# Down product of small experts with both activation halves in one stationary tile; last sums and norm on twelve loads and ScalarE's statistics

## The chip, the cores and the metric

The program runs on one core of one Trainium2 chip. Its time is device time in microseconds for one execution. Three executions of the kernel before took 1718.29, 1720.52 and 1721.14 us (median 1720.52). A further execution was recorded by the hardware profiler; it took 1708.54 us, and its span, from the first to the last recorded instruction, is 1706.7 us.

## The reference

One layer of a decoder runs for 256 prompt rows and 64 sample rows with the same weights: three groups of heads (convolution, sparse attention, retention), a projection and a layer norm. Then comes the part that matters here, a mixture of 32 experts of which each row takes 4, and the last norm. All of it is float32.

```python
def expert_block(args):
    xblk, e = args
    hu = jnp.dot(xblk, w_up[e]) + b_up[e]
    g = jnp.minimum(hu[:, 0::2], SWIGLU_LIMIT)
    u = jnp.clip(hu[:, 1::2], -SWIGLU_LIMIT, SWIGLU_LIMIT)
    act = (u + 1.0) * g * jax.nn.sigmoid(SWIGLU_ALPHA * g)
    return jnp.dot(act, w_down[e]) + b_down[e]
...
yb = lax.map(expert_block, (xb, block_e)).reshape(R, D)
out = jnp.zeros((N + 1, D), jnp.float32).at[row_tok].add(yb.astype(jnp.float32) * row_gate[:, None])
...
y = layer_norm(DEEPNORM_ALPHA * h + ffn + ple, ln2_g, ln2_b)
```

`w_up[e]` is 1024 x 2048 and `w_down[e]` 1024 x 1024: 12 MiB of weights for an expert, which have to be read from memory once.

## The kernel before

Up to about 490 us the kernel does attention, retention, the first norm and the routing. From there to about 1650 us it streams the experts; the rest gathers the results and norms them.

**An item** is one expert with up to 128 of its rows. Weights arrive as chunks of 128 x 2048 floats (1 MiB): 8 for the up product, 4 for the down product, `PER = 12` to an item, in a ring of six buffers `chunk_in`. SyncE issues the load of a chunk when the sixth chunk before it has been used up (`lo_ready`). TensorE multiplies at full speed in a format with a short mantissa (fp32r), so each operand is split. ScalarE copies a chunk into `w_hi`, rounded (line 1205, `part`), VectorE subtracts it from the chunk into `w_lo` (line 1743, `low`). Both are rings of three; ScalarE may write the next chunk into a place only when TensorE has released it (`chunk_used`). The program runs each engine's list of instructions in order; engines meet at semaphores.

**Rows.** `gather` fetches an item's rows, TensorE turns them (`turn_x`), ScalarE rounds them (`rows_copy`, line 1163) and VectorE takes the rest (`rows_low`, lines 1752 and 1755). A table of flags, `is_many`, computed on the chip, tells whether an expert has more than 64 rows. For one with at most 64 the rounded rows and the rests lie side by side in one tile of 128 columns, so that the up product needs two passes (8 matmuls to a chunk) and not three (12 matmuls). The sums then stand in two halves of 64 rows that have to be added: when TensorE turns the hidden rows back (`turn_hidden`, 32 matmuls of 64 columns), its moving matrix `turner`, set by VectorE for each item (`set_turner`, line 1758), holds the identity twice, so that the turn also adds. With more than 64 rows it is turned in two halves, one after the other through the same two banks of PSUM.

**Hidden.** VectorE adds the bias and clips (`hidden_rows`, lines 1771 to 1791), ScalarE takes the sigmoid (`squash`, line 1192, always 128 rows wide), VectorE multiplies (line 1799), ScalarE rounds (`hidden_high`, line 1196, always 128 wide), VectorE takes the rest (`hidden_low`, line 1806). The down product of every item has three passes: high by `w_hi`, low by `w_hi`, high by `w_lo`, 12 matmuls to a chunk. ScalarE copies the result out of PSUM (`result_copy`, line 1188) and GpSimd scatters it to `y_dram` (line 1942).

**Order.** In item i TensorE runs turn(i), up product(i+1), turn of the rows of i+2, down product(i). VectorE and ScalarE run through the twelve chunks as parts 0 to 11; parts 8 to 11 are the chunks of the down product, parts 0 to 7 those of the up product. Parts 0 to 2 stand ahead of the hidden rows, part 3 and the rest behind.

**End.** SyncE loads the four chosen results of each row back (lines 524 to 527), VectorE adds them with their gates (line 1871) and norms each tile of rows: two BN_STATS, an aggregate, a root on ScalarE, a reciprocal, and three passes over 1024 columns (lines 1282, 1873, 1874). GpSimd stores the tile (line 1966). Three tiles follow one another on VectorE.

## Time and profile before

| | us |
|---|---|
| median of three runs | 1720.52 |
| profiled execution | 1708.54 |
| its span | 1706.7 |
| PE busy | 1470.8 (86%) |
| VectorE (DVE) busy | 1289.7 (76%) |
| ScalarE (ACT) busy | 1007.1 (59%) |
| `w_lo` of a chunk, 384 times | 2.287 each |
| `w_hi` of a chunk, 376 times under line 1205 | 1.917 each |

The shares are means over stages that differ: in the attention stage other things count than in the stream of experts. The stream is read item by item: the time from one item's start of the sigmoid on ScalarE to the next one's is the item's period. Busy times of one engine may overlap a little where an instruction begins before the one before has ended. A number in brackets behind a row of the timeline is idle time ahead of it, and the arrow names what ended it.

### The profile page before, as it was taken

To read this page: it belongs to the slowest core of one execution; us is meant where nothing else is said; L and a number is where in the kernel's file an instruction comes from. 1 tells how busy PE (TensorE), PEld (TensorE's weight loads), DVE (VectorE), ACT (ScalarE), POOL (GpSimd) and SP (SyncE) were. 2 spreads that over 40 slices of the span, in tenths; PEclk is the share of its full clock that TensorE was granted. 3 is DMA by queue.
4 is the path that set the end of the run, shared out by engine and by line. 5 is a ranking of instruction groups with operands and counts; after the bars stand their busy time and mean duration, and the time that the engine had idled before them with its cause. 6 is when DMAs were issued, how large, how long until landed. Compare 5 with 4: busy or idle time off the path is not lost.

```text
span 1706.7 us, 22653 instructions
## 1 busy us (share of the span) xinstructions
PE 1470.8 (86%) x6949; PEld 1136.5 (67%) x6950; DVE 1289.7 (76%) x1327; ACT 1007.1 (59%) x878; POOL 306.2 (18%) x416
## 2 busy tenths in 40 slices
PE   6983677899989999999999999999998999999950
PEld 4761566554447777777777777777887778778740
DVE  0246564764568899999799999999878997998836
ACT  0111323510147788887688888788756876887620
POOL 5303988800300100010000100100000010000000
PEclk9995787769888999999899999999988999999875
DMA  9984353151348999999799999999977998899742
GB/s 354 359 244 142 91 203 142 28 192 53 134 189 328 350 387 390 384 393 382 261 384 383 390 384 388 384 383 393 362 271 273 389 393 321 327 391 366 272 148 71
DMA packets 123930, 498.52 MB, mean 292 GB/s; under 512 B 20977, under 2 KB 46146, under 8 KB 89618
## 3 DMA queue, kind: packets, MB, share of 16 engines
q1 hardware_dynamic: 103122, 454.56, 70.4%
q0 software_dynamic: 14768, 29.16, 4.9%
q10 hardware_dynamic: 5984, 14.11, 2.4%
q8 instruction: 28, 0.46, 0.1%
q14 instruction: 28, 0.23, 0.0%
HBM read 499.43 MB, written 26.25 MB: 308 GB/s over the span
## 4 chain that ended last, share of the span: by engine, by line
PE 50%; DVE 18%; issue 13%; ACT 8%; SPq 6%; DMA 5%; DVEq 1%; ACTq 0%; POOL 0%; POOLq 0%
PE psum L533 47%; DVE w_lo L1743 9%; ACT w_hi L1205 5%; SPq L388 4%; PE psum L536 3%; DMA arena<-in_w_up 3%; DMA early<-in_pages 1%; DVE arena L1799 1%; DVE arena L1871 1%; DVE arena L1262 1%; DVE arena L1390 1%; DVE arena L1389 1%; DVE arena L1291 1%; ACT arena L1183 1%; SPq L385 1%
## 5 line engine op out<-in xcount | busy, mean ns | idle before, releaser
L1743 DVE TENSOR_TENSOR w_lo<-arena,w_hi 128x2048 fp32r<-128x2048 f32 x384 | 860.9, 2287 | 53.1 <-ACT w_hi L1205 48.8
L1205 ACT ACTIVATE w_hi<-arena 128x2048 fp32r<-128x2048 f32 x376 | 715.3, 1917 | 235.0 <-PE psum L533 234.4
L533 PE MATMUL psum<-w_hi,x_split 128*128 128x512 f32 x2208 | 580.8, 398 | 11.2 <-DVE x_split L1806 6.1
L533 PEld LDWEIGHTS psum<-w_hi,x_split 128*128 128x128 f32 x2208 | 416.8, 191 | 98.7 <-issue 8.5
L533 PE MATMUL psum<-w_lo,x_split 128*128 128x512 f32 x1536 | 432.8, 404 | 49.6 <-DVE w_lo L1743 44.9
L533 PE MATMUL psum<-arena 128*128 128x64 f32 (+10 forms) x2258 | 398.5, 352 | 50.9 <-DMA arena<-in_w_in 17.0
L533 PEld LDWEIGHTS psum<-arena 128*128 128x128 f32 (+4 forms) x2258 | 316.9, 207 | 134.3 <-issue 76.6
L533 PEld LDWEIGHTS psum<-w_lo,x_split 128*128 128x128 f32 x1536 | 282.4, 191 | 155.0 <-DVE w_lo L1743 101.8
L1942 POOL DMA_INDIRECT y_dram<-y_part,arena x32 | 49.9, 1559 | 1044.0 <-ACT y_part L1188 952.4
L536 PE MATMUL psum<-arena 128*128 128x128 f32 (+4 forms) x501 | 80.2, 312 | 66.5 <-ACT arena L1067 28.9
L536 PEld LDWEIGHTS psum<-arena 128*128 128x128 f32 (+4 forms) x501 | 66.0, 158 | 81.3 <-issue 37.3
L1291 DVE TENSOR_REDUCE arena<-early 128x32 f32<-128x2048 f32 x16 | 35.8, 2281 | 109.4 <-DMA early<-in_pages 109.4
L1898 POOL TENSOR_SCALAR arena<-arena,conv_w 128x256 f32<-128x256 f32 (+1 forms) x120 | 84.5, 704 | 11.8
L1899 POOL TENSOR_TENSOR arena<-arena 128x256 f32<-128x256 f32 (+1 forms) x120 | 68.6, 572 | 10.0
L1183 ACT ACTIVATE arena<-psum 128x512 f32<-128x512 f32 x128 | 65.4, 596 | 4.5 <-PE psum L533 3.9
L533 PE MATMUL psum<-early,arena 128*128 128x512 f32 (+1 forms) x152 | 65.5, 634 | 0.0
L1035 ACT ACTIVATE arena<-psum 128x320 f32<-128x320 f32 x23 | 10.1, 437 | 91.2 <-PE psum L533 90.5
L1936 POOL DMA_INDIRECT arena<-h_dram,arena x32 | 39.0, 1219 | 69.2 <-PE psum L536 55.6
L1262 DVE COPY arena<-psum 128x128 f32<-128x128 f32 (+5 forms) x62 | 26.2, 435 | 32.7 <-PE psum L536 21.1
L533 PEld LDWEIGHTS psum<-early,arena 128*128 128x128 f32 (+1 forms) x152 | 25.0, 178 | 37.5 <-issue 37.4
L1755 DVE TENSOR_TENSOR x_split<-psum,x_split 128x512 fp32r<-128x512 f32 x27 | 18.7, 692 | 38.0 <-ACT x_split L1163 36.9
L1019 ACT ACTIVATE arena<-psum 128x512 f32<-128x512 f32 (+6 forms) x32 | 15.9, 517 | 52.0 <-PE psum L536 51.9
(216 smaller groups left out, 758.8 us busy)
## 6 DMA issues: line engine op xcount, KB each, us to landing
arena<-in_w_up SPq DMA_DIRECT2D x256, 1024.0 KB, 7.3
arena<-in_w_down SPq DMA_DIRECT2D x128, 1024.0 KB, 6.9
early<-in_pages SPq DMA_DIRECT2D x160, 128.0 KB, 2.6
arena<-in_w_in ACTq DMA_DIRECT2D x23, 512.0 KB, 7.3
arena<-in_pages POOLq DMA_DIRECT2D x32, 128.0 KB, 7.9
early<-in_pages POOLq DMA_DIRECT2D x32, 128.0 KB, 6.6
arena<-in_pages SPq DMA_DIRECT2D x32, 128.0 KB, 2.2
early<-in_w_plg SPq DMA_DIRECT2D x1, 4096.0 KB, 14.7
```

The lines of the kernel that those rows point to most:

```text
L388: eng.dma_start(dst[:, bass.ds(k * 1024 + n * 256, 256)], A["pages"][bass.ds(page, 1), :, part * 256:part * 256 + 256].rearrange("a p n -> ...
L533: return TE.matmul(out, lhsT, rhs, start=start, stop=stop, skip_group_check=True)
L536: return TE.transpose(out, in_, ident[0:in_.shape[0], 0:in_.shape[0]])
L1183: SE.activation(hu[0:CAP, n * 512:n * 512 + 512], psum[0:CAP, n, :], ACT.Copy).then_inc(hu_ready, 1)
L1205: SE.activation(w_hi[:, (8 + t) % 3], chunk_in[(8 + t) % 6], ACT.Copy).then_inc(hi_ready, 1)
L1262: last = VE.tensor_copy(dst, src)
L1291: last = VE.tensor_reduce(cm[:, b, kind].rearrange("p (a b) -> p a b", b=2), cmp_slot[:, b % 2, :, kind].rearrange("p a (b s) -> p a b s", ...
L1743: VE.tensor_tensor(w_lo[:, at], chunk_in[buf], w_hi[:, at].bitcast(f32), SUB).then_inc(lo_ready, 1)
L1898: seen(GE.tensor_scalar(tmp, src(t), conv_w[:, k, t:t + 1], None, MUL))
L1899: seen(GE.tensor_tensor(dst, dst, tmp, ADD))
L1936: pool.indirect_dma_start(out=xg, out_offset=None, in_=h_dram, in_offset=bass.IndirectOffsetOnAxis(ap=slots[:, i, 0:1].bitcast(u32), axis= ...
L1942: pool.indirect_dma_start(out=y_dram, out_offset=bass.IndirectOffsetOnAxis(ap=slots[:, i, 1:2].bitcast(u32), axis=0), in_=y_rows, in_offse ...
```

## The change

1. For experts with at most 64 rows `hidden_low` writes the rests beside the rounded values into `act_hi`, and the down product has two passes, 8 matmuls to a chunk. Upper and lower half of the result in PSUM have to be added: ScalarE copies the lower half to `y_low` (`result_copy`), VectorE adds the upper half (`result_sum`, 64 x 1024, new) and only then may GpSimd scatter. Sigmoid and rounding on ScalarE are 64 wide for them. Experts with more than 64 rows keep three passes; their result is copied in two instructions.
2. `turner` goes; a constant `folder` (the identity twice) takes its place, and the second half of a large expert is turned into banks 4 and 5, which wait for the result of the item before (`y_ready`) instead of for VectorE's reading of the first half.
3. On VectorE `rows_low` moves from between parts 9 and 10 to between parts 10 and 11.
4. The results at the end come in twelve loads of one choice each. ScalarE takes the mean (a Copy with an accumulated sum) and the squared distance (a Square with an accumulated sum) of each row; VectorE norms in two passes and does the sums of the second tile before the norm of the first, those of the third before the norm of the second.

```diff
-            def turn_half(rhs, inc):
+            def turn_half(rhs, to):
...
+                        last = mm(psum[:, to + s, j * HALF:(j + 1) * HALF], cols, rhs, True, True)
+                return last
...
                 with pe.If(many_slots > 0):
-                    turn_half(turner, 1)
-                    pe.wait_ge(turned_read, i * 2 + 1)
-                    turn_half(ident[:, HALF:CAP], 1)
+                    turn_half(ident[:, 0:HALF], 6).then_inc(hu_turned, 1)
+                    if not begin:
+                        pe.wait_ge(y_ready, i)
+                    turn_half(ident[:, HALF:CAP], 4).then_inc(hu_turned, 1)
                 with pe.If(many_slots < 1):
-                    turn_half(turner, 2)
+                    turn_half(folder, 6).then_inc(hu_turned, 2)
...
-            def down_product(i, s, first):
+            def down_product(i, s, first, many_slots):
...
+                with pe.If(many_slots > 0):
+                    product(((act_hi, w_hi), (act_lo, w_hi), (act_hi, w_lo)))
+                with pe.If(many_slots < 1):
+                    product(((act_hi, w_hi), (act_hi, w_lo)))
...
-            def result_copy(i, used):
-                act.wait_ge(chunk_used, used + 3)
-                act.wait_ge(y_sent, i * 16 + 16)
-                SE.activation(y_rows.rearrange("p (c n) -> p c n", c=2), psum[:, 4:6, :], ACT.Copy).then_inc(y_ready, 1)
+            def result_copy(i, used, many_slots):
+                with act.If(many_slots > 0):
+                    act.wait_ge(chunk_used, used + 3)
+                    act.wait_ge(y_sent, i * 16 + 16)
+                    SE.activation(y_rows[:, 0:512], psum[:, 4, :], ACT.Copy).then_inc(y_half, 1)
+                    SE.activation(y_rows[:, 512:D], psum[:, 5, :], ACT.Copy).then_inc(y_ready, 1)
+                with act.If(many_slots < 1):
+                    act.wait_ge(chunk_used, used + 3)
+                    act.wait_ge(y_sent, i * 16 + 16)
+                    SE.activation(y_low.rearrange("p (c n) -> p c n", c=2), psum[HALF:CAP, 4:6, :], ACT.Copy).then_inc(y_half, 1)
...
-            def set_turner(i):
...
+                with dve.If(many_slots < 1):
+                    dve.wait_ge(act_hi_ready, i + 1)
+                    VE.tensor_tensor(act_hi[:, :, HALF:], act_sb[:, :, 0:HALF], act_hi[:, :, 0:HALF].bitcast(f32), SUB).then_inc(act_lo_ready, 1)
+
+            def result_sum(i, many_slots):
+                with dve.If(many_slots < 1):
+                    dve.wait_ge(y_half, i + 1)
+                    VE.tensor_tensor(y_rows[0:HALF].rearrange("p (c n) -> p c n", c=2), psum[0:HALF, 4:6, :],
+                                     y_low.rearrange("p (c n) -> p c n", c=2), ADD).then_inc(y_ready, 1)
...
                 for t in range(3):
                     part(t)
+                if not begin:
+                    result_sum(i - 1, is_many(i - 1))
                 hidden_rows(i, e, here)
...
-                for t in range(5, 8):
+                for t in range(5, 11):
                     part(t)
-                set_turner(i + 1)
-                part(8)
-                part(9)
                 if end < NE - 1:
                     rows_low(i + 2, is_many(i + 2))
-                part(10)
                 part(11)
...
+            rows = y_dram.rearrange("(t k) d -> t k d", k=TOPK)
+            for m in range(3):
+                for k in range(TOPK):
+                    sp.dma_start(y_tok[m][k], rows[m * 128:m * 128 + MT[m], k]).then_inc(y_here[m * TOPK + k], 16)
...
+                SE.activation(spare, acc[0:M, m], ACT.Copy, scale=-1.0 / D, accum_out=mean).then_inc(y_mean, 1)
+                SE.activation(spare, acc[0:M, m], ACT.Square, bias=mean, accum_out=y_sq[0:M, m:m + 1]).then_inc(square_ready, 1)
+                SE.activation(y_std[0:M, m:m + 1], y_sq[0:M, m:m + 1], ACT.Sqrt).then_inc(std2_ready, 1)
...
+                tail(VE.reciprocal(v, v))
+                tail(VE.scalar_tensor_tensor(out=a, in0=a, scalar=y_mu[0:M, m:m + 1], in1=ln2[0:M, 0], op0=ADD, op1=MUL))
+                VE.scalar_tensor_tensor(out=a, in0=a, scalar=v, in1=ln2[0:M, 1], op0=MUL, op1=ADD).then_inc(y_out, 1)
+            weigh_choices(0)
+            weigh_choices(1)
+            spread_of(0)
+            norm_rows(0)
+            weigh_choices(2)
+            spread_of(1)
+            norm_rows(1)
+            spread_of(2)
+            norm_rows(2)
```

How the change moves instructions is shown at three places of the first item of the stream. The first is on VectorE, from part 5 to part 11. Before: parts 5 to 7, the turner, parts 8 and 9, `rows_low` in its two forms, parts 10 and 11 (the trailing x2).

```order
L1743 TENSOR_TENSOR w_lo<-arena,w_hi 128x2048 [waits hi_ready] x3
L1758 SCALAR_TENSOR_TENSOR arena<-arena 128x64
L1743 TENSOR_TENSOR w_lo<-arena,w_hi 128x2048 [waits hi_ready] x2
L1746 TENSOR_LOAD page_ids
L1746 ISA x2
L1750 COMPARE_AND_BRANCH
L1752 TENSOR_TENSOR x_split<-psum,x_split 128x1024 [waits xhi_ready]
L1750 UNCONDITIONAL_BRANCH
L1753 COMPARE_AND_BRANCH
L1755 TENSOR_TENSOR x_split<-psum,x_split 128x8x64 [waits xhi_ready]
L1753 UNCONDITIONAL_BRANCH
L1743 TENSOR_TENSOR w_lo<-arena,w_hi 128x2048 [waits hi_ready] x2
```

Now, at the same place (`L1783` is the `w_lo` subtraction, `L1792` and `L1795` are `rows_low`):

```order
L1783 TENSOR_TENSOR w_lo<-arena,w_hi 128x2048 [waits hi_ready] x6
L1786 TENSOR_LOAD page_ids
L1786 ISA x2
L1790 COMPARE_AND_BRANCH
L1792 TENSOR_TENSOR x_split<-psum,x_split 128x1024 [waits xhi_ready]
L1790 UNCONDITIONAL_BRANCH
L1793 COMPARE_AND_BRANCH
L1795 TENSOR_TENSOR x_split<-psum,x_split 128x8x64 [waits xhi_ready]
L1793 UNCONDITIONAL_BRANCH
L1783 TENSOR_TENSOR w_lo<-arena,w_hi 128x2048 [waits hi_ready]
```

The turner is gone and part 10 stands ahead of `rows_low`. The second place is on VectorE in the loop over the experts, between part 2 and the hidden rows, now (`L1849` is `result_sum`, `L1807` the first instruction of the hidden rows; before, the branch to the hidden rows followed part 2 at once):

```order
L1783 TENSOR_TENSOR w_lo<-arena,w_hi 128x2048 [waits hi_ready]
L1786 ISA
L1786 TENSOR_LOAD page_ids
L1786 ISA x2
L1847 COMPARE_AND_BRANCH
L1849 TENSOR_TENSOR y_part<-psum,y_part 64x1024 [waits y_half]
L1847 UNCONDITIONAL_BRANCH
L1820 COMPARE_AND_BRANCH
```

A load of the flag of the item before, a branch and the sum were put between. The third place is on TensorE, the last chunk of the three-pass down product and the two-pass form behind it, which is new (`L969` and `L971` choose between them):

```order
L535 MATMUL psum<-w_hi,x_split 128x512 x8
L535 MATMUL psum<-w_lo,x_split 128x512 x4
L969 UNCONDITIONAL_BRANCH
L971 COMPARE_AND_BRANCH
L535 MATMUL psum<-w_hi,x_split 128x512 x4
L535 MATMUL psum<-w_lo,x_split 128x512 x4
L535 MATMUL psum<-w_hi,x_split 128x512 x4
L535 MATMUL psum<-w_lo,x_split 128x512 x4
L535 MATMUL psum<-w_hi,x_split 128x512 x4
L535 MATMUL psum<-w_lo,x_split 128x512 x4
L535 MATMUL psum<-w_hi,x_split 128x512 x4
L535 MATMUL psum<-w_lo,x_split 128x512 x4
```

A chunk of the two-pass form has 4 matmuls by `w_hi` and 4 by `w_lo`; nothing stands between the chunks but their waits.

## Rows read from the trace of the kernel before

**Rows 1.** Busy time of the engines in two stretches of the stream (header first).

```profile
core 0: us, PE busy (x) PEld busy (x) DVE busy (x) ACT busy (x) POOL busy (x), PEclk, DMA share, GB/s
891.99:925.14 33.15, 31.37 (x154) 25.23 (x153) 31.25 (x22) 28.10 (x21) 2.81 (x2) 1.00 0.99 393
...
1226.00:1259.00 33.00, 30.83 (x152) 27.20 (x151) 20.86 (x19) 16.71 (x14) 3.06 (x2) 0.84 0.67 261
```

**Rows 2.** Timeline (start, us, engine, line, operation): sigmoid of items 8 to 11.

```profile
796.78 1.04 ACT L1192 ACTIVATE arena<-arena 128x1024 f32<-128x1024 f32 x1
...
843.49 1.05 ACT L1192 ACTIVATE arena<-arena 128x1024 f32<-128x1024 f32 x1
...
877.49 1.04 ACT L1192 ACTIVATE arena<-arena 128x1024 f32<-128x1024 f32 x1
...
910.64 1.04 ACT L1192 ACTIVATE arena<-arena 128x1024 f32<-128x1024 f32 x1
```

**Rows 3.** Timeline, one period of small experts, from the down product on.

```profile
863.29 11.09 DVE L1743 TENSOR_TENSOR w_lo<-arena,w_hi 128x2048 fp32r<-128x2048 f32 x5
...
864.41 1.98 PE L533 MATMUL psum<-w_hi,x_split 128*128 128x512 f32 x8
...
867.13 1.98 PE L533 MATMUL psum<-w_hi,x_split 128*128 128x512 f32 x8
...
875.67 1.92 ACT L1205 ACTIVATE w_hi<-arena 128x2048 fp32r<-128x2048 f32 x1 [2.79 <-PE psum L533]
...
877.62 2.29 DVE L1743 TENSOR_TENSOR w_lo<-arena,w_hi 128x2048 fp32r<-128x2048 f32 x1 [0.48 <-ACT w_hi L1205]
...
892.95 1.94 ACT L1205 ACTIVATE w_hi<-arena 128x2048 fp32r<-128x2048 f32 x1
...
895.83 0.69 DVE L1755 TENSOR_TENSOR x_split<-psum,x_split 128x512 fp32r<-128x512 f32 x1 [1.09 <-ACT x_split L1163]
```

**Rows 4.** DMA queues, stretch 1000 to 1033.2 us: packets, MB, share of 16 engines.

```profile
q1 hardware_dynamic: 2244, 12.62, 98.1%
```

**Rows 5.** Groups by line: count, busy us, mean ns, idle before.

```profile
L1755 DVE TENSOR_TENSOR x_split<-psum,x_split 128x512 fp32r<-128x512 f32 x27 | 18.7, 692 | 38.0 <-ACT x_split L1163 36.9 <-issue 1.1
...
L1871 DVE SCALAR_TENSOR_TENSOR arena<-arena 128x1024 f32<-128x1024 f32 (+1 forms) x12 | 15.4, 1281 | 17.5 <-DMA arena<-y_dram 17.2
...
L1758 DVE SCALAR_TENSOR_TENSOR arena<-arena 128x64 f32<-128x64 f32 x32 | 9.0, 281 | 0.0
...
L1752 DVE TENSOR_TENSOR x_split<-psum,x_split 128x1024 fp32r<-128x1024 f32 x5 | 6.1, 1225 | 7.0 <-ACT x_split L1163 7.0
```

**Rows 6.** Timeline around the turns of two large experts.

```profile
818.13 0.69 DVE L1755 TENSOR_TENSOR x_split<-psum,x_split 128x512 fp32r<-128x512 f32 x1 [2.61 <-ACT x_split L1163]
...
825.57 3.87 PE L533 MATMUL psum<-arena 128*128 128x64 f32 x32
...
829.92 0.68 DVE L1771 TENSOR_TENSOR arena<-psum,arena 128x512 f32<-128x512 f32 x1
...
1289.15 1.00 ACT L1188 ACTIVATE y_part<-psum 128x1024 f32<-128x1024 f32 x1
...
1292.83 7.09 PE L533 MATMUL psum<-arena 128*128 128x64 f32 x32 [1.82 <-DVE arena L1772]
```

**Rows 7.** Timeline from the last item's down product to the last norm.

```profile
1635.54 3.75 PE L533 MATMUL psum<-w_hi,x_split 128*128 128x512 f32 x8 [6.12 <-DVE x_split L1806]
...
1649.07 1.02 ACT L1188 ACTIVATE y_part<-psum 128x1024 f32<-128x1024 f32 x1 [6.21 <-PE psum L533]
...
1654.19 0.36 SPq L524 DMA_DIRECT2D arena<-y_dram  x1
...
1662.37 5.25 DVE L1871 SCALAR_TENSOR_TENSOR arena<-arena 128x1024 f32<-128x1024 f32 x4 [17.18 <-DMA arena<-y_dram]
...
1673.23 5.24 DVE L1871 SCALAR_TENSOR_TENSOR arena<-arena 128x1024 f32<-128x1024 f32 x4
...
1693.68 1.22 DVE L1874 TENSOR_TENSOR arena<-arena 64x1024 f32<-64x1024 f32 x1
```

More of the change, by code:

```diff
@@ L291, in build @@
         stats2, mv2, rstd2 = ec.take(2, 6), ec.take(2), ec.take(1)
-        turner, turn_fold, few, many_f = ec.take(HALF), ec.take(HALF), ec.take(NI + 8), ec.take(NI + 8)
+        y_sum, y_mu, y_sq, y_std = ec.take(3), ec.take(3), ec.take(3), ec.take(3)
+        folder, many_f = ec.take(HALF), ec.take(NI + 8)
         ln2 = split(hu, (2, D))
@@ L948, in up_product, with product @@
                     product(((x_hi, w_hi), (x_hi, w_lo)))
[L950 removed]
+            def down_product(i, s, first, many_slots):
                 pe.wait_ge(act_hi_ready, i + 1)
                 pe.wait_ge(act_lo_ready, i + 1)
[L953 to L962 removed]
+                def product(passes):
+                    for q in range(4):
+                        at = (first + q) % 3
+                        pe.wait_ge(hi_ready, s + (q + 1))
+                        for n_pass, (x, w) in enumerate(passes):
+                            if w is w_lo:
+                                pe.wait_ge(lo_ready, s + (q + 1))
+                            for a, c in ((0, 0), (0, 1), (1, 0), (1, 1)):
+                                last = mm(psum[0:CAP, 4 + c, :], x[:, 2 * q + a], w[:, at, a * D + c * 512:a * D + c * 512 + 512],
+                                          q == 0 and n_pass == 0 and a == 0, q == 3 and n_pass == len(passes) - 1 and a == 1)
+                        last.then_inc(chunk_used, 1)
+                with pe.If(many_slots > 0):
+                    product(((act_hi, w_hi), (act_lo, w_hi), (act_hi, w_lo)))
+                with pe.If(many_slots < 1):
+                    product(((act_hi, w_hi), (act_hi, w_lo)))
             def is_many(i):
@@ L967, in item @@
             def item(i, begin, end):
[L968 removed]
+                here = is_many(i)
+                turn_hidden(i, here, i + 1 if end == NE else i + 2, begin)
                 if end < NE:
@@ L1735, in _ @@
             VE.memset(gg, 0.0)
+            VE.memset(act_sb, 0.0)
+            dve.wait_ge(rows_out, 16 * 13)
+            VE.memset(y_rows[HALF:CAP], 0.0)
             VE.memset(act_lo.bitcast(f32), 0.0)
@@ L1755, in rows_low @@
                     VE.tensor_tensor(x_hi[:, :, HALF:], turned[:, :, 0:HALF], x_hi[:, :, 0:HALF].bitcast(f32), SUB).then_inc(xlo_ready, 1)
-            def set_turner(i):
-                VE.scalar_tensor_tensor(out=turner, in0=turn_fold, scalar=few[:, bass.ds(i, 1)], in1=ident[:, 0:HALF], op0=MUL, op1=ADD)\
-                    .then_inc(turner_ready, 1)
             LINKS = 5
@@ L1765, in hidden_rows, with half @@
                 bias = bup[:, bass.ds(e, 1)].rearrange("p a (s j) -> p (a s) j", s=2)
-                sums = [psum[:, 6 + s, :].rearrange("p (j n) -> p j n", j=8) for s in range(2)]
-                def half(cols, turned, bank_read, g_done, weight, at):
+                def half(cols, at_bank, turned, bank_read, g_done, weight, at):
                     dve.wait_ge(hu_turned, i * 2 + turned)
+                    sums = [psum[:, at_bank + s, :].rearrange("p (j n) -> p j n", j=8) for s in range(2)]
                     g, u = gg[:, :, cols], uu[:, :, cols]
@@ L1822, in item @@
                     part(3)
+                    result_sum(i, here)
                     return
```

130 lines of the change are left out of this document (65 added, 65 removed).

## The prediction

> **What bounds the kernel now.** I read the page's slices first: the stream of experts takes about 1160 of 1707 us, so its period counts most. The busy times by stretch come next [rows 1]. In a period of an expert with few rows three things are nearly full at once: TensorE 31.37 of 33.15 us, VectorE 31.25, and the DMA engines with a share of 0.99. The starts of the sigmoid give the periods [rows 2]: 877.49 to 910.64 is a period between two small experts, 33.15; 796.78 to 843.49, with a large expert in it, is 46.71; the one behind it, 34.04. The groups by line count 27 small and 5 large experts [rows 5]. From their places, 17 periods lie between two small experts, 5 hold a large one, 4 lie ahead of a large one, 4 behind one, and one is the first.
>
> The timeline of one such period shows the handshake [rows 3]. A chunk of the down product takes TensorE 864.41 to 867.13, 2.72 us for 12 matmuls, 0.227 each. VectorE makes a `w_lo` in 11.09/5 = 2.22 us. So TensorE holds the down product back and VectorE the up product. VectorE is idle 33.15 - 31.25 = 1.90 us: 1.09 ahead of `rows_low`, 0.48 ahead of part 3, and 0.33 in small pieces. The 0.48 goes back to ScalarE, which itself had waited 2.79 us for TensorE to release the buffer. The weight queue is busy for 98.1% of the time [rows 4]. This leaves the small period little room: it cannot fall below 0.99 x 33.15 = 32.8 us while the DMA engines move the same bytes at the same rate.
>
> The timelines around the turns of large experts [rows 6] and of the tail [rows 7] I read last. Both show waits that nothing covers: 1.82 us between the two halves of a turn, 17.18 us ahead of the first sum.
>
> **The change part by part.** The terms are made against the profiled execution, 1708.54 us, which lies 12.0 below the median of 1720.52; I carry the difference over to the median.
>
> *Small period, 17 times.* TensorE loses 4 x 4 matmuls, 16 x 0.227 = 3.6 us, and falls to 27.7: it no longer bounds. VectorE loses the turner, 0.28, and gains `result_sum` [rows 5]. This form is not in the trace. Below it lies half the elements out of PSUM, 0.69 (L1755); above it the sum of the tail, 1.28 (L1871); nearest is L1752, which also reads 1024 elements of PSUM with a second operand: 1.22. That is the value I take. It should wait for nothing: ScalarE's copy of the lower half may start when TensorE ends, which is earlier than now, while VectorE first does parts 0 to 2. `rows_low` behind part 10 finds its rows copied, so the 1.09 goes; part 10 moves up to 895.83 - 1.09 = 894.74 and its `w_hi` is there at 892.95 + 1.94 = 894.89, so 0.15 comes in its place [rows 3]. The 0.48 goes because TensorE releases the buffer earlier; the 0.33 stays. VectorE then needs 31.25 - 0.28 + 1.22 + 0.33 + 0.15 = 32.67, just below the DMA's 32.8. I take 32.9, since two engines near their limits rarely meet without a loss: -0.25 x 17 = **-4.3**. Bounds: 32.0 (12.58 MB at 393 GB/s, if the share of 0.99 still holds gaps), and 33.15 and a little more, if waits of 0.5 come back.
>
> *Ahead of a large expert, 4 times.* The large expert's up product has three passes and TensorE bounds it. It is reached 4 matmuls earlier behind the last `w_lo`, 0.9, and the 0.25 is added: -1.2 x 4 = **-4.8**.
>
> *A large expert behind a small one, 4 times.* Before its turn VectorE waited 2.61 us for the copied rows [rows 6]. Now part 10 comes first and waits only for its `w_hi`. The second half of the turn no longer waits for VectorE's two reads (0.68 each from 829.92) but for the sum of the item before, which stands at the same place of VectorE's list and takes 1.22: no difference. So what part 10 gains is kept, something between 0 and 2.6; I take 1.2: -1.2 x 4 = **-4.8**. That TensorE has 3.6 us less to do there is lost in this wait. The granted clock of 0.84 in such a stretch [rows 1], a mean of the levels 2.4 and 1.2 GHz, stays.
>
> *The large expert behind a large one, once.* Its banks are free when ScalarE's copy ends, 1289.15 + 1.00 = 1290.15 [rows 6], which is before the first half of the turn ends (1292.83 - 1.82 = 1291.01). The wait of 1.82 goes. Behind it the same 32 matmuls took 7.09 and not 3.87, which is the lower of the two clock levels; TensorE had been idle before. Without the idle time I expect 3.87: -1.82 - 3.22 = **-5.0**; if the clock falls all the same, -1.8.
>
> *Behind a large expert, 4 times, and the first period:* 0. The large down product keeps its three passes and bounds there. Two more settings of constants on VectorE lie ahead of the stream beside its waits; uncovered they would be a microsecond each.
>
> *The last expert.* From the start of its down product to ScalarE's copy 13.5 us go for 48 matmuls [rows 7]; 32 take two thirds: -4.5. Sigmoid and rounding at half their width give at most 0.5 each in the same chain. `result_sum` and its wait cost 1.3 and the released ring of buffers holds the fourth chunk back somewhat: **-3**.
>
> *The tail.* The first load is issued at 1654.19 and the first sum starts at 1662.37 [rows 7], 8.18 us later, with 2.1 MB to move. At 393 GB/s [rows 1] these are 5.3 us, so some 2.9 are fixed. With 0.5 MB it is 4.2: -4.0 (bounds 0 and -5.3). From one tile's first sum to the next one's it is 1673.23 - 1662.37 = 10.86, of which the sums are 5.25 and the norm 5.61. The new norm has on VectorE two passes of about 1.28 (L1871's form) and three small instructions with their handshakes, some 0.7: 3.3. ScalarE's statistics, two passes of about 1.0 (its 1024 elements in L1188 and L1192), lie beside the next tile's sums, for the last tile beside the second one's norm of 3.3, which is only just enough; without cover they add 2.5 once. 3 x 2.3 = -6.9, together **-11** (bounds -6 and -14). Storing the last tile stays.
>
> The sum: -4.3 - 4.8 - 4.8 - 5.0 - 3 - 11 = -32.9. 1708.5 becomes 1675.6, the median 1720.5 becomes **1687**.
>
> **Rivals.**
>
> *Only the ends gain.* The small period stays at 33.15, as the share of 0.99 [rows 1] was the bound all along, and what large experts win is waited for at the next load. For it: the queue's 98.1% [rows 4]. Against it: around large experts the share is 0.67 [rows 1], so loads are not late there. Time: 1720.5 - 3 - 11 = 1706.
>
> *More.* All of VectorE's waits go, and loads follow at 393 GB/s: 32.2 a period, -0.95 x 17 = -16; ahead of large experts -1.9 x 4; then -4.8, -5, -3 and -12: 1672. Against it: the share of 0.99.
>
> *Slower, by the clock.* In small items TensorE's idle time grows from 1.8 to about 5 us. The longest piece stands behind part 2, where the next `w_lo` now comes after the sum and the reading of the hidden rows. Around large experts idle pieces go with a granted clock of 0.84 [rows 1] and turns of 7.09 for 3.87 [rows 6]. If the same befell every small item, its 27.7 us would be 27.7/0.84 = 33.0, and with some 1.9 us of waits 34.9: 1.75 x 27 = +47, with -14 at the ends 1754. It decides from a granted clock of about 0.88, where the 27 items lose what the ends give. Against it: the down product leaves few gaps near the turns, and the 1.8 us of idle time that a small period has now go with a granted clock of 1.00 [rows 1].
>
> *Loads one after another.* If each of the twelve loads paid the fixed 2.9 us alone, the last would land 8 x 4.2 + 4 x 3.6 = 48 us after the issue, and not some 17 us; the tail would be 23 us longer than forecast: 1710. Against it: loads of 1 MiB, several under way, fill the queue to 98.1% [rows 4], so fixed parts overlap. The Trainium skill speaks for this rival in "DMA: Bandwidth & Descriptors", section "Bandwidth": batch DMAs to 1 MiB or more for 75% of peak. By its section "Anatomy of one DMA", which fits 2.0 us and the bytes at 436 GB/s for one load, twelve single loads would take an estimated 36 us, and the time would be about 1698. The trace of before has no load of half a megabyte in a row to show it.
>
> *The change does not do what it says*, say because the flag of each item sends all to the three-pass form, and the new tail loses to its handshakes what it saves: 1720.
>
> **How the numbers follow.** Forecast 0.61 (its own range 1678 to 1697), only the ends 0.17, more 0.12, slower by the clock 0.05, loads one after another 0.03, without effect 0.02. The range of 1673 to 1706 holds the forecast, nearly all of the ends and half of "more". About 0.2%, 3.4 us, is what a measurement can tell from no change. Faster: 0.61 + 0.17 + 0.12 + 0.03 = 0.93; same 0.02; slower 0.05.
>
> **What would show it.** In the profile after: sigmoid starts of small items 32.7 to 33.0 apart; `result_sum` 27 times at about 1.2 us with no idle time ahead; no idle time ahead of `rows_low`; the granted clock still 1.00 there; ScalarE's `w_hi` sometimes waiting for a load; the turn of the large expert behind a large one without a gap and twice 3.87; the first sum about 4.2 us behind the issue of its load; about 7 us less from the first sum to the last norm. The forecast is wrong if small periods stay above 33.1, if TensorE's clock falls in them, or if the sums of the tail wait for their loads.

## The result, and the profile after

Five runs of the changed kernel took 1701.85 to 1709.94 us, median 1705.84; the kernel before 1720.57. The ratio is 0.9918 (95% interval 0.9893 to 0.9943). The change gains 15 us, not the 33 of the forecast. In a second series the ratio was 0.9897 (0.9864 to 0.9930). The profiled execution took 1701.85 us; its span is 1700.2.

The starts of the sigmoid on ScalarE (timeline of the kernel after: start, us, engine, line, operation) give the periods, as in [rows 2]:

```profile
883.58 0.61 ACT L1218 ACTIVATE arena<-arena 128x512 f32<-128x512 f32 x1
915.39 0.61 ACT L1218 ACTIVATE arena<-arena 128x512 f32<-128x512 f32 x1
952.04 0.62 ACT L1218 ACTIVATE arena<-arena 128x512 f32<-128x512 f32 x1
986.58 0.62 ACT L1218 ACTIVATE arena<-arena 128x512 f32<-128x512 f32 x1
```

The second and the third period, 36.65 and 34.54 us, are between small experts, where the kernel before had 33.15 throughout. The busy times of such a stretch stand against those of an undisturbed one (kernel after, by windows; they answer to [rows 1]):

```profile
core 0: us, PE busy (x) PEld busy (x) DVE busy (x) ACT busy (x) POOL busy (x), PEclk, DMA share, GB/s
...
915.39:952.04 36.65, 32.73 (x134) 25.41 (x133) 32.98 (x23) 27.24 (x22) 3.57 (x4) 0.86 0.98 388
1018.53:1051.25 32.72, 28.80 (x137) 21.99 (x136) 32.00 (x22) 27.24 (x22) 2.53 (x3) 1.00 0.98 390
```

Undisturbed, the small period is 32.72 us, a little better than forecast (32.9). In the long one the granted clock (PEclk, where 1.00 is 2.4 GHz) is 0.86 and TensorE is busy 4 us longer with the same work. TensorE's timeline shows where it begins (kernel after, from the third chunk of a down product to the next up product; idle time ahead and its cause in brackets):

```profile
934.19 1.07 PE L535 MATMUL psum<-w_hi,x_split 128*128 128x512 f32 x4
935.86 1.20 PE L535 MATMUL psum<-w_lo,x_split 128*128 128x512 f32 x4 [0.60 <-DVE w_lo L1783]
936.89 1.08 PE L535 MATMUL psum<-w_hi,x_split 128*128 128x512 f32 x4
938.65 1.20 PE L535 MATMUL psum<-w_lo,x_split 128*128 128x512 f32 x4 [0.68 <-DVE w_lo L1783]
940.38 6.29 PE L535 MATMUL psum<-arena 128*128 128x64 f32 x32 [0.52 <-issue]
946.42 2.05 PE L535 MATMUL psum<-w_hi,x_split 128*128 128x512 f32 x4
...
1043.51 3.97 PE L535 MATMUL psum<-arena 128*128 128x64 f32 x32 [0.51 <-issue]
1047.29 1.18 PE L535 MATMUL psum<-w_hi,x_split 128*128 128x512 f32 x4
```

TensorE now waits for `w_lo` of parts 10 and 11, and 0.5 us go on the way into the turn (the end of the loop, the load of the expert's flag, two branches), which nothing covers any more since it has no matmuls left to work on. Before, none of the three idle pieces was there: the 12 matmuls of a chunk followed one another [rows 3], and the turn followed the last of them at once (kernel before, timeline of TensorE):

```profile
868.95 1.07 PE L533 MATMUL psum<-w_lo,x_split 128*128 128x512 f32 x4
869.86 3.87 PE L533 MATMUL psum<-arena 128*128 128x64 f32 x32
873.53 1.18 PE L533 MATMUL psum<-w_hi,x_split 128*128 128x512 f32 x4
```

Behind the pieces the turn of 32 matmuls takes 6.29 us in the slow item after the change, 3.97 in another one. The next four matmuls take 2.05 and not 1.18. The mean granted clock is 0.55 in the 10 us from the start of the slow turn and 1.00 in as long a stretch from the start of the other: the step from 2.4 to 1.2 GHz.

I set the periods of the two profiled executions against each other by their kind, beside the forecast. The last column is a kernel of the experiments below in which TensorE's idle pieces are filled.

| us, against the profile of before | forecast | after | filled |
|---|---|---|---|
| ahead of the stream | 0 | +9.7 | +13.9 |
| first period | 0 | -1.6 | -1.8 |
| 17 small periods | -4.3 | +1.6 | -10.7 |
| 4 ahead of a large expert | -4.8 | +2.4 | -1.4 |
| 4 large behind small | -4.8 | -4.6 | -14.6 |
| large behind large | -5.0 | -6.4 | -5.1 |
| 4 behind a large one | 0 | 0.0 | 0.0 |
| from the last sigmoid to the end | -14 | -7.7 | -8.2 |
| sum | -32.9 | -6.6 | -27.8 |

The first line needs care. The stream starts at 526.6 us in the profile of before and at 536.3 in the one after. Most timed runs of before lie in two groups, around 1719 us and around 1707, and their mean granted clocks go with them, 0.907 and 0.915; the profiled execution of before (1708.54) belongs to the faster and rarer group. So most of this line seems to be absent from the medians, and the sum without it, -16.3, is near the measured -15 and -17. The clock in the stretch before the stream shows the same (kernel after, then kernel before, windows):

```profile
240.00:345.00 105.00, 88.18 (x505) 70.34 (x501) 56.26 (x181) 40.32 (x116) 88.40 (x147) 0.69 0.28 90
```

```profile
240.00:345.00 105.00, 83.62 (x550) 65.34 (x547) 64.48 (x200) 42.24 (x119) 88.18 (x148) 0.78 0.27 91
```

The new settings ahead of the stream do not make this line: set side by side, VectorE's instructions of the two profiles run 1.2 us early at 247 us and 11.9 late from 354 us on, and the first work that the change alters starts at 435.8 us in the kernel before. What lowers the clock in that stretch stays open.

VectorE's new sum and `rows_low` did what was forecast (kernel after, groups by line: count, busy us, mean ns, idle before; they answer to [rows 5]):

```profile
L1849 DVE TENSOR_TENSOR y_part<-psum,y_part 64x1024 f32<-64x1024 f32 x27 | 32.6, 1207 | 2.7 <-ACT y_part L1210 2.7
...
L1795 DVE TENSOR_TENSOR x_split<-psum,x_split 128x512 fp32r<-128x512 f32 x27 | 18.5, 684 | 4.7 <-ACT x_split L1175 3.6 <-issue 1.1
```

The sum takes 1207 ns (forecast 1.22 us) and waits once, for the last expert; `rows_low` waits 4.7 us in all, where it waited 38.0.

The tail (kernel after, timeline; answers to [rows 7]):

```profile
1649.25 0.97 POOL L2005 DMA_INDIRECT y_dram<-y_part,arena  x1 [17.24 <-DVE y_part L1849]
1654.37 7.49 SPq L529 DMA_DIRECT2D arena<-y_dram  x12
1658.96 1.28 DVE L1911 SCALAR_TENSOR_TENSOR arena<-arena 128x1024 f32<-128x1024 f32 x1 [10.49 <-DMA arena<-y_dram]
1660.95 2.60 DVE L1911 SCALAR_TENSOR_TENSOR arena<-arena 128x1024 f32<-128x1024 f32 x2 [0.70 <-DMA arena<-y_dram]
...
1669.09 1.28 DVE L1911 SCALAR_TENSOR_TENSOR arena<-arena 128x1024 f32<-128x1024 f32 x1 [0.73 <-DMA arena<-y_dram]
...
1672.58 1.28 DVE L1911 SCALAR_TENSOR_TENSOR arena<-arena 128x1024 f32<-128x1024 f32 x1 [2.20 <-DMA arena<-y_dram]
...
1676.91 5.21 DVE L1911 SCALAR_TENSOR_TENSOR arena<-arena 64x1024 f32<-64x1024 f32 x4
...
1687.09 1.28 DVE L1927 SCALAR_TENSOR_TENSOR arena<-arena 64x1024 f32<-64x1024 f32 x1
```

The first sum starts 4.59 us behind the issue of its load, near the forecast 4.2. But the eight sums of the first two tiles, 1658.96 to 1673.86, take 14.9 us and not 10.5: five of the seven behind the first wait for their loads, 4.5 us in all, the eighth alone 2.20. SyncE needs 7.49 us to issue the twelve loads.

### The profile page after: what moved, and what is told of

Its sections match the earlier page's. It is cut to its first block, busy times and chain, and to the rows that moved or that the text cites. A ratio compares the mean times of both kernels' runs of the same rounds, so it can differ in the third digit from the quotient of the medians.

```text
span 1700.2 us, 22431 instructions
## 1 busy us (share of the span) xinstructions
PE 1426.1 (84%) x6517; PEld 1075.5 (63%) x6518; DVE 1304.2 (77%) x1311; ACT 991.4 (58%) x896; POOL 299.6 (18%) x416
## 4 chain that ended last, share of the span: by engine, by line
PE 39%; DVE 26%; issue 16%; ACT 8%; SPq 6%; DMA 3%; DVEq 2%; ACTq 0%; POOL 0%; POOLq 0%
PE psum L535 37%; DVE w_lo L1783 14%; SPq L391 4%; ACT w_hi L1235 4%; ACT arena L1195 2%; PE psum L538 2%; DVE y_part L1849 1%; DMA early<-in_pages 1%; DVEq L1786 1%; DVE arena L1835 1%; DMA arena<-y_dram 1%; DVE x_split L1795 1%; DVE x_split L1843 1%; DVE arena L1427 1%; DVE arena L1428 1%
## 5 line engine op out<-in xcount | busy, mean ns | idle before, releaser
L1783 DVE TENSOR_TENSOR w_lo<-arena,w_hi 128x2048 fp32r<-128x2048 f32 x384 | 861.4, 2286 | 69.2 <-ACT w_hi L1235 68.3
L535 PE MATMUL psum<-w_lo,x_split 128*128 128x512 f32 x1536 | 443.4, 411 | 82.1 <-DVE w_lo L1783 76.8
L535 PE MATMUL psum<-w_hi,x_split 128*128 128x512 f32 x1776 | 490.6, 405 | 10.6 <-DVE x_split L1843 5.9
L535 PE MATMUL psum<-arena 128*128 128x64 f32 (+10 forms) x2258 | 417.5, 363 | 62.4 <-DMA arena<-in_w_in 17.5
L535 PEld LDWEIGHTS psum<-arena 128*128 128x128 f32 (+4 forms) x2258 | 331.3, 218 | 154.5 <-issue 98.4
L535 PEld LDWEIGHTS psum<-w_hi,x_split 128*128 128x128 f32 x1776 | 341.0, 195 | 83.4 <-issue 7.9
L2005 POOL DMA_INDIRECT y_dram<-y_part,arena x32 | 38.6, 1207 | 1037.9 <-DVE y_part L1849 749.6
L538 PEld LDWEIGHTS psum<-arena 128*128 128x128 f32 (+4 forms) x501 | 66.4, 159 | 79.8 <-issue 38.9
L1999 POOL DMA_INDIRECT arena<-h_dram,arena x32 | 43.0, 1342 | 68.4 <-PE psum L538 54.9
L1073 ACT ACTIVATE arena<-arena 128x576 f32<-128x576 f32 (+1 forms) x8 | 11.3, 1415 | 50.8 <-DVE arena L1429 36.1
```

The lines of the kernel that those rows point to most:

```text
L535: return TE.matmul(out, lhsT, rhs, start=start, stop=stop, skip_group_check=True)
L538: return TE.transpose(out, in_, ident[0:in_.shape[0], 0:in_.shape[0]])
L1783: VE.tensor_tensor(w_lo[:, at], chunk_in[buf], w_hi[:, at].bitcast(f32), SUB).then_inc(lo_ready, 1)
L1999: pool.indirect_dma_start(out=xg, out_offset=None, in_=h_dram, in_offset=bass.IndirectOffsetOnAxis(ap=slots[:, i, 0:1].bitcast(u32), axis= ...
L2005: pool.indirect_dma_start(out=y_dram, out_offset=bass.IndirectOffsetOnAxis(ap=slots[:, i, 1:2].bitcast(u32), axis=0), in_=y_rows, in_offse ...
```

## The experiments

The theory: the new down product leaves TensorE idle just ahead of the turn, and in some turns the granted clock falls. Rivals: the loads are late; TensorE's own work bounds; something that the turn reads, or the traffic of the other engines, makes it slow.

**The changed kernel again** (no edit).

> The changed kernel again, for a second profile and for comparison on the same chip. Clock theory: in some periods between two small experts the granted clock falls while TensorE turns the hidden rows, after idle pieces of 0.5 to 0.7 us ahead of the turn; each such period is 2 to 5 us over 32.7. Which items it hits changes from execution to execution, so here 4 to 8 periods are long, not all the same as before; ratio 0.990 to 0.993. Load theory: long periods come from weights that arrive late; then ScalarE waits for a load just ahead of them, and they stand at the same items.

Median 1702.16, ratio 0.9897 (0.9864 to 0.9930). Four small periods are long: those up to items 2, 6, 15 and 28, where the first profile had 2, 12, 13 and 28; ahead of large experts two are long (38.82 and 37.27) and not one. Half of the places change, though the loads are the same in each execution. And ScalarE, which would meet a late load first, waits ahead of `w_hi` for TensorE alone, apart from 2.3 us in the whole stream (kernel after, groups by line), so late loads do not explain the long periods:

```profile
L1235 ACT ACTIVATE w_hi<-arena 128x2048 fp32r<-128x2048 f32 x376 | 709.1, 1920 | 225.5 <-PE psum L535 223.2
```

The stream took 1097.8 us.

**Four matmuls in the gaps.**

```diff
                             if w is w_lo:
+                                if len(passes) == 2 and q > 1:
+                                    for a in range(2):
+                                        mm(psum[0:CAP, 0, :], x[:, 2 * q + a], w_hi[:, at, a * D:a * D + 512], True, True)
                                 pe.wait_ge(lo_ready, s + (q + 1))
```

> Four matmuls more in each small expert, in the pieces where TensorE waits for w_lo of parts 10 and 11 (two each, into a bank of PSUM that is free there; nobody reads their results). Clock theory: no turn of a small expert takes more than 3.9 us, the long periods go, the stream is 10 to 14 us shorter: ratio 0.983 to 0.986 (1692 to 1696). Load theory: the long periods stay, ratio 0.991 to 0.993. Third theory (TensorE's own time bounds after all): 4 x 0.227 us more in 27 items, up to 24 us slower than the changed kernel, ratio above 1.0.

Median 1696.20, ratio 0.9851 (0.9820 to 0.9883); the stream 1089.6 us. It goes the way of the clock theory, but not all the way, and its interval still touches that of the changed kernel: the periods up to items 4, 15 and 16 are long, and one ahead of a large expert. In these the idle time that is left ahead of the turn is 0.57 us on the way into it, 0.24 ahead of part 11 (0.77 in the one ahead of a large expert) and 0.1 ahead of part 10. That more work on TensorE does not make the kernel slower excludes the theory that TensorE's own work bounds.

**Filling all the pieces.** Two more matmuls in parts 10 and 11, three behind the last, six between the halves of a large expert's turn.

```diff
+            def idle_fill(n):
+                for _ in range(n):
+                    mm(psum[0:CAP, 0, :], act_hi[:, 0], act_hi[:, 0:4], True, True)
...
                     if not begin:
+                        idle_fill(6)
                         pe.wait_ge(y_ready, i)
...
                             if w is w_lo:
+                                if len(passes) == 2 and q > 1:
+                                    idle_fill(2)
                                 pe.wait_ge(lo_ready, s + (q + 1))
...
                     product(((act_hi, w_hi), (act_hi, w_lo)))
+                    idle_fill(3)
```

> More of the same filling, all of it matmuls whose results nobody reads: two behind the w_hi matmuls of parts 10 and 11 of a small expert, three behind its last w_lo matmul (over the 0.55 us that the branch to the turn takes), six between the halves of a large expert's turn, where 1.2 to 2.3 us are waited for the result of the item before. Clock theory: no turn of a small expert over 4.1 us, the large ones' second halves 3.9 and not 6.6; all periods between small experts 32.0 to 33.0; the stream from first to last sigmoid 1096 -> 1076 to 1084; ratio 0.977 to 0.982 (1680 to 1688). Rival: the turn is slow because of what it reads or of VectorE's and ScalarE's traffic at that time; then long periods stay as with four fill matmuls, stream about 1090, ratio 0.985.

Median 1678.29, ratio 0.9762 (0.9726 to 0.9797): better than forecast for either theory, and faster than the kernels before and after. No period between small experts is over 32.8, but for the stream's first. The same place as above, in the filled kernel (timeline of TensorE; the groups without a weight tile are the filling), and then the busy times of that period:

```profile
931.05 1.07 PE L535 MATMUL psum<-w_hi,x_split 128*128 128x512 f32 x4
931.95 0.61 PE L535 MATMUL psum<-x_split 128*128 128x512 f32 x2
932.69 1.20 PE L535 MATMUL psum<-w_lo,x_split 128*128 128x512 f32 x4
933.72 1.07 PE L535 MATMUL psum<-w_hi,x_split 128*128 128x512 f32 x4
934.63 0.61 PE L535 MATMUL psum<-x_split 128*128 128x512 f32 x2
935.49 1.20 PE L535 MATMUL psum<-w_lo,x_split 128*128 128x512 f32 x4 [0.24 <-DVE w_lo L1791]
936.52 0.85 PE L535 MATMUL psum<-x_split 128*128 128x512 f32 x3
937.27 3.97 PE L535 MATMUL psum<-arena 128*128 128x64 f32 x32
941.05 1.17 PE L535 MATMUL psum<-w_hi,x_split 128*128 128x512 f32 x4
```

```profile
912.29:945.00 32.71, 30.29 (x144) 23.32 (x143) 31.99 (x22) 27.25 (x21) 2.02 (x3) 1.00 0.99 392
```

The clock stays at 1.00 and the turn at 3.97. In the turn of a large expert the second half took 6.60 us in the kernel after, behind 2.26 us of idle time, and 4.81 in the filled one, behind 0.67, where the clock still fell (timelines of TensorE, kernel after and filled kernel):

```profile
1254.78 6.60 PE L535 MATMUL psum<-arena 128*128 128x64 f32 x32 [2.26 <-DVE y_part L1849]
```

```profile
1239.72 1.64 PE L535 MATMUL psum<-x_split 128*128 128x512 f32 x6
1242.04 4.81 PE L535 MATMUL psum<-arena 128*128 128x64 f32 x32 [0.67 <-DVE y_part L1857]
```

In two of the four large experts behind a small one the second half takes 3.98 us behind 0.67 to 0.69, and these turns that keep the clock bring the period, 44.2 to 47.2 us after the change, down to 41.1. The same loss was in the kernel before (45.3 to 47.8), so 10 of the 25 us between 1096.4 and 1071.4 are not the change's; 12.3 are its small periods and 3.8 those ahead of large experts.

**The same seven matmuls elsewhere**, as a control (nothing in the large experts' turns):

```diff
                             if w is w_lo:
+                                if len(passes) == 2 and k in (4, 5, 6):
+                                    for _ in range(1 if k == 6 else 3):
+                                        mm(psum[0:CAP, 4, :], x_hi[:, 0], x_hi[:, 0:4], True, True)
                                 pe.wait_ge(lo_ready, s + (k + 1))
```

> A control for the filling: the same seven matmuls for each small expert, but in the gaps of parts 4 to 6 of the up product, 10 to 20 us away from the turn; nothing between the halves of the large turns. Theory that the idle pieces just ahead of the turn let the clock fall in it: long periods as with the changed kernel (4 to 8 in a stream of 1094 to 1108 us), ratio 0.988 to 0.993. Rival (it is TensorE's busy share over the whole period that counts): long periods rare, as with the filling ahead of the turn, stream under 1085 us, ratio under 0.984.

Median 1702.14, ratio 0.9907 (0.9874 to 0.9941), as without filling. One of its slow turns (timeline of TensorE, control):

```profile
728.52 1.20 PE L535 MATMUL psum<-w_lo,x_split 128*128 128x512 f32 x4 [0.57 <-DVE w_lo L1786]
...
731.32 1.20 PE L535 MATMUL psum<-w_lo,x_split 128*128 128x512 f32 x4 [0.69 <-DVE w_lo L1786]
733.08 4.91 PE L535 MATMUL psum<-arena 128*128 128x64 f32 x32 [0.57 <-issue]
737.76 2.05 PE L535 MATMUL psum<-w_hi,x_split 128*128 128x512 f32 x4
```

With the pieces ahead of the turn left open the clock falls, however busy TensorE is 10 us earlier. Three small periods and one ahead of a large expert were long, the least of the 4 to 8 expected; the stream took 1092.5 us, a little under the 1094 expected. What counts is the place of the idle time, not TensorE's busy share of the period.

**`rows_low` behind part 11.** The edit moves the call behind the loop over parts 5 to 11.

> The changed kernel with rows_low behind part 11 and not between parts 10 and 11. No matmul is added. TensorE's idle time ahead of the last w_lo matmuls falls by 0.6 us (1.2 ahead of a large expert). Clock theory: fewer long periods, 0 to 3 among those of small experts instead of 4 to 6, and shorter ones ahead of large experts; the undisturbed period stays 32.7; ratio 0.983 to 0.988. Rival (what matters is the idle 0.55 us ahead of the turn alone): as many long periods as with the changed kernel, ratio 0.990.

Median 1701.89, ratio 0.9910 (0.9881 to 0.9940): no gain. The periods up to items 7, 13, 14 and 28 are long. The undisturbed period was 33.2 and not 32.7, which no theory had: part 11 now waits for its `w_hi`, 0.42 us on VectorE, as part 10 does already. For the same reason TensorE's idle pieces hardly shrank (ahead of a slow turn 0.58, 0.60 and 0.57 us, where the changed kernel has 0.60, 0.68 and 0.52), so this run does not tell the two theories apart.

**`rows_low` back between parts 9 and 10.**

```diff
-                for t in range(5, 11):
+                for t in range(5, 10):
                     part(t)
                 if end < NE - 1:
                     rows_low(i + 2, is_many(i + 2))
+                part(10)
```

> The changed kernel with rows_low back between parts 9 and 10. If VectorE bounds the small period, it waits for ScalarE's copy of the rows again, 0.9 to 1.1 us, and the undisturbed period is 33.6 to 33.8: 15 to 22 us more than the changed kernel, ratio about 1.000. If the DMA engines bound it, the period stays 32.7 to 32.9, ratio 0.990.

Median 1719.03, ratio 0.9991 (0.9965 to 1.0017): without this move the whole change has no measurable gain. The wait is back (timeline of VectorE) and the period is 33.62 (windows):

```profile
658.60 0.69 DVE L1795 TENSOR_TENSOR x_split<-psum,x_split 128x512 fp32r<-128x512 f32 x1 [1.44 <-ACT x_split L1175]
```

```profile
639.62:673.24 33.62, 28.81 (x137) 22.00 (x136) 31.99 (x22) 27.35 (x21) 2.53 (x3) 1.00 0.98 385
```

VectorE's busy time is the same as undisturbed after the change, 31.99; its waits make the period.

This run also narrows the clock theory. TensorE is idle for 2.1 us in one piece ahead of the `w_lo` of part 10 here, and for some 0.5 us more on the way into many of the turns, which is more than in the changed kernel; yet no turn of a small expert behind the first takes over 4.0 us. In ten of these items the clock falls nevertheless, but for the matmuls between that piece and the turn: in one, the `w_lo` matmuls of part 10 take 1.82 us and not 1.2 (granted clock 0.62 from 728.88 to 733.32 us) and the turn behind them 3.87. The periods with such a fall are 0.1 to 0.4 us longer. So it is not the sum of the idle time that makes a turn slow; which matmuls run at the lower level depends on where the pieces stand.

**A smaller sum.** `result_sum` on 64 of 512 columns, twice; the kernel leaves out the rest of the small experts' sums.

> result_sum adds only 64 of each 512 columns (the rest of the small experts' results is left out), which takes about 1 us from VectorE in each small item and nothing from the DMA engines. If VectorE bounds the undisturbed period: 31.7 to 31.9. If the DMA engines do, with their share of 1.00: 32.4 to 32.7, with ScalarE's w_hi waiting for loads.

One execution, 1692.54 us. An undisturbed period (windows):

```profile
738.27:770.27 32.00, 28.62 (x137) 22.00 (x136) 31.15 (x21) 27.24 (x21) 2.52 (x3) 1.00 1.00 398
```

VectorE lost 0.85 us and the period 0.72: VectorE bounds the undisturbed period, though 32.00 lies a little above what was expected for that. Ahead of large experts it is 33.40 to 33.44 in three of four, where the changed kernel has 34.19 behind an undisturbed period: VectorE bounds there too, not TensorE. The DMA share is 1.00 in it; where the loads begin to bound was not tried. Five of its small periods were long.

**The tail alone**, the kernel before with the fourth part of the change.

> The kernel before with the fourth part of the change alone (twelve loads, ScalarE's statistics). Theory that the sums wait for their loads: -6 to -7, ratio 0.9955 to 0.9970. The prediction's sizes for the tail: -11, ratio 0.9935. The stretch ahead of the stream is the same as before; if the clock there is drawn anew in each execution, this profile's stream starts anywhere between 526 and 537 us, and not always at the 526.6 of the profile of before.

Median 1711.46, ratio 0.9954 (0.9927 to 0.9980). The profile has 68.1 us from the last sigmoid to the end, against 75.1. The tail is worth 7 to 8 us; by the median, this part has half of the whole gain.

**Four loads with the new norm.**

```diff
-            rows = y_dram.rearrange("(t k) d -> t k d", k=TOPK)
-            for m in range(3):
-                for k in range(TOPK):
-                    sp.dma_start(y_tok[m][k], rows[m * 128:m * 128 + MT[m], k]).then_inc(y_here[m * TOPK + k], 16)
+            rows = y_dram.rearrange("(t k) d -> t (k d)", k=TOPK)
+            sp.dma_start(arena[:, 0:2 * SLOT], rows[0:128]).then_inc(y_here[0], 16)
+            sp.dma_start(arena[:, 2 * SLOT:4 * SLOT], rows[128:256]).then_inc(y_here[1], 16)
+            for n in range(2):
+                sp.dma_start(chunk_in[4 + n][0:64], rows[256:320, n * SLOT:(n + 1) * SLOT]).then_inc(y_here[2], 16)
...
```

> The changed kernel with the results loaded by four loads as before (2 MB, 2 MB, twice 0.5 MB), the new norm kept. Theory that pieces of 4 KB arrive at 270 GB/s and pieces of 16 KB at 440: the first sum starts 3.6 us later, but the sums of the second tile end at the same time or 1 us earlier, so the time equals that of the changed kernel within 1.5 us. Prediction's theory (each load's landing counts): 4 us slower than the changed kernel.

Six runs took 1683.92 to 1720.62 us, median 1702.47, where the changed kernel of the same series has 1702.16. From the last sigmoid to the end it took 67.3 us, the changed kernel 67.5 and 65.2. Its sums (timeline of VectorE and of the load's issue):

```profile
1663.95 0.36 SPq L527 DMA_DIRECT2D arena<-y_dram  x1
...
1672.04 5.25 DVE L1912 SCALAR_TENSOR_TENSOR arena<-arena 128x1024 f32<-128x1024 f32 x4 [13.31 <-DMA arena<-y_dram]
...
1678.57 5.25 DVE L1912 SCALAR_TENSOR_TENSOR arena<-arena 128x1024 f32<-128x1024 f32 x4 [1.28 <-DMA arena<-y_dram]
```

The first sum starts 8.09 us behind the issue, but the second tile's sums end 19.9 behind it; with twelve loads 19.5 in the profile shown, and 17.3 to 20.2 in the nine profiles that have them. Cutting the loads finer brings the first sum forward, and the last of the second tile by less than these profiles differ. So the gain of the tail is that of the new norm and its order, not of the finer loads.

**Five loads, in the filled kernel** (two of 1 MB, one of 2 MB, two of 0.5 MB).

> The kernel with all filling (seven matmuls for each small expert, six in the turn of a large one), and the results in five loads: two of 1 MB (two choices) for the first tile, one of 2 MB for the second, two of 0.5 MB for the third. Theory that pieces of 8 and 16 KB arrive faster than those of 4 KB: the sums of the second tile end 2 to 4 us earlier than with twelve loads, the tail is 63 to 65 us and not 67; ratio to the kernel before 0.973 to 0.976. Rival (loads of results are slow by where they lie, however they are cut): 67, ratio 0.976.

Median 1671.20, ratio 0.9732 (0.9686 to 0.9778), which overlaps the filled kernel's own interval. The profile has 68.9 us for the end and not 63 to 65, so the expected mechanism failed: the second tile's load landed 15.4 us behind the first issue. Whether the lower median is more than the draw of the stretch ahead of the stream is open; the stream took 1071.2 us, as with twelve loads.

**The kernel before again.**

> The kernel before once more, for a second profile. Its timed runs lie around 1719 us with a few near 1707, and the profile shown took 1708.5. If the stretch ahead of the stream is drawn anew in each execution, its stream starts at 525 or at 537 us, with the stream itself 1105 us and the tail 75 us in either case; if the change made that stretch 10 us longer, it starts at 525 to 527.

One execution, 1704.99 us: the stream started at 525.2 and took 1102.9, the tail 75.1. So the profiled executions of before, and of the tail alone (524.8), all start the stream at 525 to 527, and all ten of the other kernels at 534.0 to 540.5, while the timed runs of before lie mostly 12 us above its profiled ones. So the expectation of a draw in each execution is neither shown nor excluded by these profiles, and neither is it that the change makes the longer stretch likelier. This stays open.

## Why the prediction was wrong

*The small period* was understood: it fell to 32.72, since the waits of 1.09 and 0.48 went, the sum cost 1.21 and 0.53 came ahead of part 10 (forecast 0.15). Four of the 17, the first one and those next but one behind a large expert, even took 31.8 to 32.2 in the filled kernel, so this term could have been larger than forecast. The bound named beside it, the DMA engines at 32.8, was no bound: 32.00 was reached with less work on VectorE, and moving `rows_low` alone made 0.9.

*The step that failed* is that "the granted clock still 1.00 there" would hold. The forecast counted TensorE's lost 3.6 us as slack that costs nothing, and gave the fall of the clock 0.05, as something that would befall all small items or none. It befell 4 of 17 and one or two of the four ahead of large experts, at 2 to 5 us each. So +1.6 was measured for -4.3 (-1.2 in the second profile) and +2.4 for -4.8 (+5.5). The filled kernel shows both terms without it: -10.7 and -1.4. The rival had the place of the idle time wrong: not behind part 2, but ahead of the turn, at parts 10 and 11 and on the way into it. The trace of before held the hint: the turn stood directly behind the 12 matmuls of the last chunk.

*Ahead of a large expert* the term was also mis-sized, -1.2 each against -0.36 undisturbed: VectorE bounds there, not TensorE, as the small sum showed.

*Large behind small* (-4.8, measured -4.6 and -3.3) came near in size, though not part by part: at the first large expert the wait of 2.61 us went and 1.69 came ahead of part 10, and the wait between the halves of the turn, expected the same, grew from 1.82 to 2.27. *Large behind large* (-5.0, measured -6.4: wait and slow turn both gone) was right.

*The tail*, with the last expert: -14 forecast, -7.7 measured. The norm takes 3.1 us to a tile (forecast 3.3) and the first sum came 3.6 earlier (forecast 4.0), but from there to the end of the last norm 3.1 us went and not 6.9. The step that failed is that the loads behind the first would arrive as fast as the sums use them, 1.33 us for each 0.5 MB: the first eight took 14.9 us to be added. Of the last expert's -3, 2.7 reached its scatter, but the loads were issued 5.12 us behind the scatter and not 3.32, so 0.9 was left. That piece took 3.6 to 5.8 us in the ten profiles with the new down product and 3.1 to 3.3 in the three with the old one; why was not tried.

*The rival "only the ends gain"* gave 1706 and the time was 1705.8, but that is luck: the ends gave 7.7 us and not 14, and the undisturbed small periods did get shorter, which the clock took back.

*The twelve loads* did not pay a fixed time one after another: the last sum of the second tile started 18.2 us behind the first issue. The prediction missed that the trace of before has loads of half a megabyte in a row: 23 of 512 KB on ScalarE's queue, 7.3 us in the median from issue to landing. The Trainium skill ("DMA: Bandwidth & Descriptors", section "Bandwidth") has larger loads reach more of the peak. The traces agree: the second tile's results were there 14.6 us behind the first issue as one load of 2 MB and after 16.1 to 18.9 as the last of eight loads of 0.5 MB; but the sums of that tile then started together and ended no earlier. The prediction's estimate of 36 us rests on a fit for loads that GpSimd issues, and these are SyncE's.

## What to carry to other kernels

Time taken from an engine that is not the last to finish is not free when the gap lies in front of a stretch in which the granted clock can fall: look at what follows the new gap, not only at who bounds the period. Matmuls that nobody reads, placed where the engine waits anyway, gave 24 us here, some two thirds of them at small experts; those seven at another place of the period gave nothing. And where loads feed a chain at the end, compare the landing of the last one that the chain needs, not of the first.

## What the runs showed of the hardware

- The same 32 matmuls of the turn took 3.9 us or 4.8 to 7.1, by which of the clock's two levels (2.4 and 1.2 GHz) was granted. In the three profiles with the old down product no turn of a small expert behind the first was slow. With 1.5 to 2.4 us of idle time in three pieces just ahead of it, 5 to 7 of 22 such turns were slow in each of six profiles, partly in other items each time; with 0.2 to 0.9 us left and none of it on the way into the turn, no turn in two profiles.
- With one piece of 2.1 us further ahead and about 0.5 us on the way into the turn (`rows_low` early), no such turn was slow; in ten items the granted clock fell for the matmuls between the long piece and the turn.
- The loads of the second tile's results were there 14.6 us behind the first issue as one load of 2 MB, 15.4 in the kernel with five loads, and 16.1 to 18.9 as four of 0.5 MB behind four others (nine profiles). SyncE took 7.49 us to issue twelve loads in a row in the profile shown.
- Ahead of the stream the same work, 247 to 354 us in the kernel before, took 12 to 14 us longer in three profiles of changed kernels, with a granted clock of 0.66 to 0.69 between 240 and 345 us and not 0.78.
